# Streaming encoder step on eight cores: weight transfers of two ring slots, memory keys and values in pieces, reordered start and openings

## The chip, the cores and the metric

One Trainium2 chip; the program runs on 8 of its cores at once. Each core has its own TensorE (PE), VectorE (DVE), ScalarE (ACT), GpSimd (POOL) and SyncE (SP), and 16 DMA engines of its own; cores 0 to 3 sit on one die, 4 to 7 on the other. The metric is the device time in microseconds of the slowest core, the median of several runs.

## The reference, cut to what matters

Two requests (1024 prompt frames, 32 sample frames) go through two layers that share one set of weights. All arithmetic is float32.

```python
h = rms_norm(x, g)                                   # layer 0
proj = h @ w_in_even                                 # u | q | k | v
y_a = s5_mixer(u, ...)                               # diagonal state space, scan, gated
y_b = swa_attention(rope(q), rope(k), v, past_k, past_v, sinks)
x = x + concat([y_a, y_b]) @ w_out_even
B, C, z = split(rms_norm(x, g) @ w_in_odd, 3)        # layer 1 has this in place of the above
x = x + (B * conv3(C * z)) @ w_out_odd
# both layers then:
x = x + cross_attention(rms_norm(x, g), mem_k, mem_v, wq, wo)     # 256 memory tokens
up = rms_norm(x, g) @ ffn_w_up                       # gate | value, 2 x 2816 columns
x = x + (silu(conv3(gate)) * value) @ ffn_w_down
y = rms_norm(x, g_final)
```

The memory's keys and values are projected from `mem_prompt` for both layers and are outputs as well; the sample request reads cached ones.

## The kernel before

Each core keeps 106 prompt frames (100 of its own and 6 of halo) and the 32 sample frames as columns, `X` [128, 8, 138], the 1024 features in 8 tiles of 128. Only the state space's input `u` is computed for all frames on every core, over the whole context `XC`, in four column chunks of 128, 320, 320 and 290 frames.

**Weights.** Every core reads every weight from memory in blocks of 128 by 1024 numbers (512 KB). Four blocks are held (`WU`), the other 244 stream through a ring `W` of `RING` = 6 slots, in the order that `stream_order()` writes out. SP issues one transfer per block (`block_at`, L1283), in order; block n goes to slot n % 6 and waits until block n - 6 has been used up (`w_used`). PE takes the blocks with `weights()`, which waits for that slot's `w_loaded`. `columns()` multiplies a block with 8 tiles of the input, `rows()` adds 8 output tiles, `closing_rows()` does the last two blocks of a sum, bank by bank, and counts both as used at its end.

**Order of PE.** `schedule()` writes the first part out as a list of steps: four `u` chunks (`inputs_u`, L949), with memory key and value units (`kv_unit`, `v_pair`, one or two blocks each) as filling, then `project`, `transposes`, six steps of window attention (`scores`, `turned`, `values`) with the state space's products between them, the read-out and the gate. Then come `cross(0)`, `ffn(0)`, `mixer`, `cross(1)`, `ffn(1)` and the final norm. In the feed-forward one step f takes three blocks: gate, value, and the down block of f - 2.

**Start.** ACT squares the tiles of a context chunk (L1491) and POOL adds them up (`summed`, L1329 and L1332); PE sums the result over partitions with a product by `ONES` (L965), ACT makes the reciprocal root (`rstd`), and DVE scales each `u` product by it (`spread`, L417) while it also computes the state space's parameters. `spread` frees the PSUM bank that the product sat in; six banks serve 16 products.

**Norms.** At each of five norms DVE adds the closed sum to `X` (L693) and makes `XG` in three groups of tiles, xg0 to xg2 (L699); PE's first block of the next stage waits for each group in turn. ACT squares, POOL folds the squares (L1402, L1405), PE totals them.

**Memory keys and values of other origin.** POOL issues their loads: `KB0` (two of 1 MB, L1409, after `within`), layer 1's own keys and values `KVA[1]` back from memory (two of 1 MB, L1414), and `KB1` (two of 1 MB, L1419, after output blocks 0 and 4 of `cross(0)`).

Of the kernel before, what the change touches and what calls it, by code (L numbers as in the profile page):

```python
# [17 lines left out]
P = 128  # L18
# [60 lines left out]
def schedule():  # L79
# [81 lines left out]
def build(nc, a):  # L161
    with ExitStack() as ctx:
# [141 lines left out]
        w_ld = [sem(f"w_loaded{s}") for s in range(RING)]  # L304
# [54 lines left out]
        def _(dv):  # L359
# [342 lines left out]
            def cross(l, h0):  # L702
                q, v, ac, te = f"x{l}", cv[l], ca[l], cp[l]
                def blend(i, nm):

                    dv.wait_ge(kv_ld[l][i], 16 * (1 + l))
# [124 lines left out]
        def _(pe):  # L831
            taken = [0]

            def weights(name):
# [5 lines left out]
                pe.wait_ge(w_ld[n % RING], 16 * (n // RING + 1))  # L840
# [3 lines left out]
            def columns(name, out, rhs, opens=None):  # L844


                w = weights(name)
                for k in range(KT):
                    if opens and k % 3 == 0:
                        pe.wait_ge(*nv[opens].at(f"xg{k // 3}"))  # L850
# [90 lines left out]

            def inputs_u(c):
# [3 lines left out]
                for t in range(4):  # L946
# [12 lines left out]
                    if t == (3, 2, 1, 1)[c]:  # L959
                        pe.wait_ge(xsum, KT * (c + 1))  # L960
                        if c == 1:
                            pe.wait_ge(xrs, 1)
                        if c > 1:
                            pe.wait_ge(kv_copy, 2 * c - 2)
                        pe.matmul(PS[:, 7, 0:PCH[c].stop - s0], ONES[:], ACC[:, c % 2, 0:PCH[c].stop - s0], start=True, stop=True).then_inc(xtot, 1)  # L965
# [43 lines left out]
            def turned(j):  # L1009

                if j >= 1:
                    pe.wait_ge(*aa.at(f"yb{j - 1}"))
                for kv, x in enumerate("ab"):
# [13 lines left out]
            def transposes():  # L1027
# [3 lines left out]
                for ri in range(2):  # L1031
                    for tq in range(4):
                        n = 4 * ri + tq
                        if n >= 2:
                            pe.wait_ge(par_act, n)
                        for t in range(4):
                            mm = pe.transpose(PS[:, 4 + n % 2, t * P:(t + 1) * P], (PR, PI)[ri][:, 4 * tq + t].rearrange("p i c -> p (i c)"), IDENT[:])
# [97 lines left out]
            def cross(l, prev, h0):  # L1135
                q, v, ac, te = f"x{l}", cv[l], ca[l], cp[l]

                def query(j):
                    if j >= 2:
                        pe.wait_ge(*v.at(f"q{j - 2}"))  # L1140
                    columns(("wq", l, j), PS[:, 3 + j % 2, h0:RW], xg(h0), q if j == 0 else None)

                def scores(h):
                    if h == 0:
                        pe.wait_ge(kv_copy, 24)
                        pe.wait_ge(kv_ld[l][0], 16 * (1 + l))
# [35 lines left out]
                def values(h):  # L1182
                    if h == 0:
                        pe.wait_ge(kv_copy, 32)
                        pe.wait_ge(kv_ld[l][1], 16 * (1 + l))
# [28 lines left out]
                query(0)  # L1214
                total(q, h0)
                for j in (1, 2, 3):
# [26 lines left out]
            def ffn(l, prev, h):  # L1243
                q, v = f"f{l}", fv[l]
                for f in range(FT):
                    if f < FT:
                        for c, b, was, h1 in (("gate", 3, "ge", h), ("val", 5, "hv", h + 2)):
                            if f >= 2:
                                pe.wait_ge(*v.at(f"{was}{f - 2}"))
                            columns(("up", l, f, c), PS[:, b + f % 2, h1:RW], xg(h1), q if f == 0 and c == "gate" else None)  # L1250
                            if f == 0 and c == "gate":
                                total(q, h)
# [7 lines left out]
            def mixer(h):  # L1260
                v = mv
                for o in range(KT + 1):
                    if o < KT:
                        for c, b, was, lag, h1 in (("c", 3, "c", 1, h), ("z", 4, "cz", 1, h), ("b", 5 + o % 2, "yb", 2, h + 2)):
                            if o >= lag:
                                pe.wait_ge(*v.at(f"{was}{o - lag}"))
                            columns(("mix", o, c), PS[:, b, h1:RW], xg(h1), "c1" if o == 0 and c == "c" else None)
                            if o == 0 and c == "c":
                                total("c1", h)
                    if o:  # L1270
# [11 lines left out]
        def _(sp):  # L1282
            def block_at(n):  # L1283

                if n >= RING:
                    sp.wait_ge(w_used, n - RING + 1)
                sp.dma_start(W[:, n % RING, :], a["w"][n + HELD]).then_inc(w_ld[n % RING], 16)
# [6 lines left out]

            sp.dma_start(WU[0][:, 0:4 * P], a["w"][0][:, 0:4 * P]).then_inc(wu_ld[0], 16)
            context_at(0, 0)
            sp.dma_start(WU[0][:, 4 * P:], a["w"][0][:, 4 * P:]).then_inc(wu_ld[4], 16)
            context_at(0, 1)
# [7 lines left out]
            block_at(1)  # L1306
# [4 lines left out]
            for n in range(2, len(ORDER) - HELD):  # L1311
# [8 lines left out]
        def _(pool):  # L1320
# [16 lines left out]
            summed(0)  # L1337
# [509 lines left out]
```

## Time and profile before

| | us |
|---|---|
| three timed runs, median (lowest to highest) | 675.16 (673.65 to 675.6) |
| the profiled execution's own time | 675.92 |
| its span on the slowest core (core 7) | 673.9 |
| spans of the eight cores | 663.9 to 673.9 |

The span runs from the first to the last instruction of a core; some 2 us of the execution's time lie around it. The profile is of one execution; all windows below are in microseconds from the start of a core's span, and the rows are core 7's where no other core is named. A matmul of float32 numbers appears as two records, so a block of 8 products counts "x16".

### The profile page before, as it was taken

The page shows a single profiled execution, that of the slowest core. Times are in us where ns is not written, and L with a number is a line of the kernel's source. Part 1 is how long each engine was busy: PE and PEld are TensorE (multiplying, and loading weights), DVE is VectorE, ACT ScalarE, POOL GpSimd, SP SyncE. Part 2 cuts the span into 40 slices and gives each one's busy share as a digit, 9 for nine tenths or more (in the row PEclk, how much of TensorE's full clock was granted, in tenths as well). Part 3 has the DMA queues.
Part 4 walks back from the last instruction along what each step waited for, and adds up shares of the span by engine and source line. Part 5 has one row for each costly group of instructions (what it writes and reads, how often), then busy time and mean ns, then how long its engine had stood idle before and what let it go on. Part 6 is the DMA issues. An engine that isn't in the chain of part 4 may idle for free.

```text
span 673.9 us, 12330 instructions; the slowest of 8 cores (663.9 to 673.9 us)
## 1 busy us (share of the span) xinstructions
PE 651.0 (97%) x5038; PEld 598.6 (89%) x5038; DVE 338.7 (50%) x985; ACT 120.0 (18%) x363; POOL 106.5 (16%) x129
## 2 busy tenths in 40 slices
PE   7799999999999999997999999999999999999997
PEld 7577868777888899987999999999999899999996
DVE  3689977465799702512433333453345143444444
ACT  1412000433310023120211111110011221111112
POOL 1758423104780001001000000000000010000000
PEclk8799999999999999997999999999999999999999
DMA  8971279996447798839888888878897378889882
GB/s 233 305 225 48 83 232 251 148 283 214 135 115 216 252 308 242 272 99 291 263 289 284 283 284 283 281 248 287 281 286 239 104 253 284 291 287 303 282 304 87
DMA packets 49719, 159.28 MB, mean 236 GB/s; under 512 B 6656, under 2 KB 13328, under 8 KB 48528
## 3 DMA queue, kind: packets, MB, share of 16 engines
q1 hardware_dynamic: 40512, 136.26, 63.4%
q0 software_dynamic: 3280, 15.29, 9.1%
q10 hardware_dynamic: 5872, 6.96, 3.6%
q8 instruction: 40, 0.66, 0.4%
q14 instruction: 15, 0.12, 0.1%
HBM read 150.06 MB, written 9.35 MB: 237 GB/s over the span
## 4 chain that ended last, share of the span: by engine, by line
PE 88%; DMA 5%; DVE 2%; ACT 1%; POOL 1%; issue 1%; SPq 0%; ACTq 0%; POOLq 0%; DVEq 0%
PE PS L851 45%; PE PS L859 16%; PE PS L957 8%; PE PS L913 7%; DMA W<-in_w 3%; PE PS L874 2%; DMA WU<-in_w 2%; PE PS L1190 1%; PE PS L898 1%; PE PS L1152 1%; DVE X L693 1%; DVE XG L699 1%; PE PS L1049 1%; PE PS L1016 1%; PE PS L1129 1%
## 5 line engine op out<-in xcount | busy, mean ns | idle before, releaser
L851 PE MATMUL PS<-XG,W 128*128 128x136 f32 (+3 forms) x2048 | 248.0, 278 | 2.4 <-DVE XG L699 2.3
L851 PEld LDWEIGHTS PS<-XG,W 128*128 128x128 f32 x2048 | 241.2, 189 | 4.2 <-DVE XG L699 3.4
L859 PE MATMUL PS<-HID,W 128*128 128x136 f32 (+2 forms) x768 | 95.3, 277 | 0.0
L859 PEld LDWEIGHTS PS<-HID,W 128*128 128x128 f32 x768 | 91.2, 189 | 0.0
L773 DVE TENSOR_TENSOR G<-PS,RSTD 128x106 f32<-128x106 f32 (+1 forms) x44 | 11.7, 267 | 127.9 <-PE PS L851 122.5
L957 PE MATMUL PS<-XC,WU 128*128 128x320 f32 (+2 forms) x256 | 63.1, 408 | 3.1 <-DMA XC<-in_ctx 2.1
L957 PEld LDWEIGHTS PS<-XC,WU 128*128 128x128 f32 x256 | 46.8, 205 | 18.3 <-issue 4.2
L851 PE MATMUL PS<-MR,W 128*128 128x256 f32 x256 | 57.8, 382 | 0.0
L851 PEld LDWEIGHTS PS<-MR,W 128*128 128x128 f32 x256 | 47.9, 190 | 8.2 <-issue 1.2
L913 PE MATMUL PS<-W,MR 128*128 128x256 f32 x224 | 49.6, 381 | 0.0
L913 PEld LDWEIGHTS PS<-W,MR 128*128 128x128 f32 x224 | 42.2, 190 | 8.1 <-issue 2.5
L1631 ACT ACTIVATE STG<-G 128x2 f32<-128x2 f32 x52 | 10.8, 207 | 211.6 <-DVE G L756 211.6
L1402 POOL TENSOR_TENSOR SQ<-SQ 128x414 f32<-128x414 f32 (+2 forms) x5 | 4.5, 903 | 268.6 <-ACT SQ L1582 268.6
L762 DVE SCALAR_TENSOR_TENSOR TAP<-G,COL,TAP 128x138 f32<-128x138 f32 (+2 forms) x104 | 37.5, 360 | 3.7
L693 DVE TENSOR_TENSOR X<-X,PS 128x414 f32<-128x414 f32 (+7 forms) x18 | 9.5, 528 | 45.1 <-PE PS L874 43.2
L859 PE MATMUL PS<-XO,W 128*128 128x138 f32 (+1 forms) x192 | 22.8, 280 | 0.9 <-ACT XO L1624 0.9
L859 PEld LDWEIGHTS PS<-XO,W 128*128 128x128 f32 x192 | 22.4, 190 | 1.4 <-ACT XO L1624 1.4
L1332 POOL TENSOR_TENSOR ACC<-ACC,SQX 128x320 f32<-128x320 f32 (+2 forms) x28 | 22.2, 791 | 4.0 <-POOL ACC L1329 0.2
L1639 ACT ACTIVATE SG<-TAP 128x138 f32<-128x138 f32 (+1 forms) x44 | 14.0, 318 | 34.7 <-DVE TAP L762 34.7
L1582 ACT ACTIVATE SQ<-X 128x414 f32<-128x414 f32 (+7 forms) x18 | 9.1, 507 | 55.3 <-DVE X L697 41.5
L851 PE MATMUL PS<-XC,W 128*128 128x140 f32 (+1 forms) x96 | 17.8, 341 | 0.0
L851 PEld LDWEIGHTS PS<-XC,W 128*128 128x128 f32 x96 | 13.9, 189 | 3.6
(299 smaller groups left out, 709.7 us busy)
## 6 DMA issues: line engine op xcount, KB each, us to landing
W<-in_w SPq DMA_DIRECT2D x244, 512.0 KB, 5.6
KVB<-in_smemkv POOLq DMA_DIRECT2D x4, 1024.0 KB, 10.3
XC<-in_ctx SPq DMA_DIRECT2D x4, 640.0 KB, 15.4
scratch_uj<-UJ ACTq DMA_DIRECT2D x4, 532.0 KB, 12.1
UG<-scratch_uj POOLq DMA_DIRECT2D x8, 266.0 KB, 14.9
out_memkv<-KVS ACTq DMA_DIRECT2D x8, 256.0 KB, 8.4
TMR<-scratch_tm POOLq DMA_DIRECT2D x1, 2048.0 KB, 9.3
WU<-in_w SPq DMA_DIRECT2D x3, 512.0 KB, 10.0
```

Source lines behind the costliest of these rows:

```text
L693: dv.tensor_tensor(x, x, PS[:, b, 0:w * RW].rearrange("p (o t) -> p o t", o=w)[:, :, h:], ALU.add).then_inc(add[prev], 1)
L762: dv.scalar_tensor_tensor(out=TAP[:, e, h:], in0=g[:, j + h:j + ROW], scalar=col(wname, j * width + f), in1=TAP[:, e, h:], op0=ALU.mult, o ...
L773: dv.tensor_tensor(G[:, e, 2 + h:2 + AW], PS[:, 3 + e, h:AW], RSTD[:, h:AW], ALU.mult).then_inc(*v.next(f"ga{f}"))
L851: mm = pe.matmul(out, w[:, k * P:(k + 1) * P], rhs(k), start=k == 0, stop=k == KT - 1)
L859: mm = pe.matmul(acc(o, h), w[:, o * P:(o + 1) * P], x, start=first and o % 3 == 0, stop=closes is not None, skip_group_check=True)
L874: mm = pe.matmul(acc(o, h), w[:, o * P:(o + 1) * P], x, start=False, stop=w is wb, skip_group_check=True)
L913: mm = pe.matmul(PS[:, b, m * NMEM:(m + 1) * NMEM].rearrange("p (u c) -> p u c", u=2), MR[:, k, m * P:(m + 1) * P], both[:, :, k * P:(k + ...
L957: mm = pe.matmul(PS[:, (n + 2) % 6, 0:cols], WU[t][:, k * P:(k + 1) * P], XC[:, k, s0:s0 + cols], start=k == 0, stop=k == KT - 1)
L1332: pool.tensor_tensor(ACC[:, c % 2, 0:cols], ACC[:, c % 2, 0:cols], SQX[:, k % 4, 0:cols], ALU.add).then_inc(xsum, 1)
L1582: act.activation(SQ[:, 3 * b:3 * b + w, h:], X[:, 3 * b:3 * b + w, h:], ACT.Square).then_inc(*na[q].next(f"sq{b}"))
L1631: act.activation(STG[:, i, 0:2, o], G[:, e, AW:AW + 2], ACT.Copy).then_inc(*done.next(f"sa{o}"))
L1639: act.activation(SG[:, f % 2, h:], TAP[:, f % 2, h:], ACT.Silu).then_inc(*fa[l].next(f"silu{f}"))
```

## The change

1. **Weights.** SP issues 122 transfers, each of two neighbouring slots. The pair of blocks n and n + 1 waits until blocks n - 6 and n - 5 are both used. Three semaphores, one for each pair of slots, take the place of six.
2. **Start.** The first context chunk's two transfers move from SP's queue to the head of ACT's, and the gain vector from ACT's to SP's. POOL's first sum no longer waits for the last held weight block, and precedes the issue of five small loads. PE's total of chunk 0 stands after the first product of chunk 1.
3. **Attention.** The key and value units are dealt out differently, same number in all, so that two stand between `values(0)` and `turned(1)`. `transposes` goes round four PSUM banks in place of two.
4. **Openings.** `opening_columns()` takes the first two blocks behind a norm together: six products on xg0, six on xg1, four on xg2, then the total.
5. **Memory keys and values.** `KB0` is loaded in eight pieces of 256 KB, each after one more key or value block; `KVA[1]` and `KB1` in sixteen pieces of 256 KB, one after each gate block f = 3 to 18 of `ffn(0)`.

```diff
+        s += kv(1 if i in (1, NT) else 2) + ([("values", i - 1)] if i else []) + kv(2 if i == 1 else 0)
-        s += kv(3 if i == 0 else 2 if i < NT else 1) + ([("values", i - 1)] if i else [])
...
-                pe.wait_ge(w_ld[n % RING], 16 * (n // RING + 1))
+                pe.wait_ge(w_ld[n % RING // 2], 16 * (n // RING + 1))
...
+            def opening_columns(opens, name_a, out_a, rhs_a, name_b, out_b, rhs_b):
+                wa, wb = weights(name_a), weights(name_b)
+                for k in (0, 3):
+                    for w, out, rhs in ((wa, out_a, rhs_a), (wb, out_b, rhs_b)):
+                        if w is wa:
+                            pe.wait_ge(*nv[opens].at(f"xg{k // 3}"))
+                        for j in range(k, k + 3):
+                            pe.matmul(out, w[:, j * P:(j + 1) * P], rhs(j), start=j == 0, stop=False)
+                pe.wait_ge(*nv[opens].at("xg2"))
+                for w, out, rhs in ((wa, out_a, rhs_a), (wb, out_b, rhs_b)):
+                    for j in (6, 7):
+                        mm = pe.matmul(out, w[:, j * P:(j + 1) * P], rhs(j), start=False, stop=j == 7)
+                    mm.then_inc(w_used, 1)
...
-                    if t == (3, 2, 1, 1)[c]:
...
+                    if (c, t) == (1, 0):
+                        chunk_total(0)
+                    if c and t == (0, 2, 1, 1)[c]:
+                        chunk_total(c)
...
-                        if n >= 2:
-                            pe.wait_ge(par_act, n)
+                        if n >= 4:
+                            pe.wait_ge(par_act, n - 2)
...
+                            mm = pe.transpose(PS[:, (4, 5, 2, 3)[n % 4], t * P:(t + 1) * P], (PR, PI)[ri][:, 4 * tq + t].rearrange("p i c -> p (i c)"), IDENT[:])
...
-                    sp.wait_ge(w_used, n - RING + 1)
-                sp.dma_start(W[:, n % RING, :], a["w"][n + HELD]).then_inc(w_ld[n % RING], 16)
+                    sp.wait_ge(w_used, n - RING + 2)
+                sp.dma_start(W[:, n % RING:n % RING + 2, :], a["w"][n + HELD:n + HELD + 2].rearrange("n p b -> p n b")).then_inc(w_ld[n % RING // 2], 16)
...
-            pool.wait_ge(wu_ld[3], 16)
+            summed(0)
...
+                for p in range(4):
+                    pool.wait_ge(w_used, NTH[KV_UNITS[22 + 4 * i + p]] + 1)
+                    pool.dma_start(KB0[:, i, 512 * p:512 * p + 512], a["smemkv"][i][:, 512 * p:512 * p + 512]).then_inc(kv_ld[0][i], 16)
...
+            for f in range(16):
+                i, p = f // 8, f % 4
+                cols = slice(512 * p, 512 * p + 512)
+                pool.wait_ge(w_used, NTH["up", 0, f + 3, "gate"] + 1)
+                if f // 4 % 2:
+                    pool.dma_start(KB1[:, i, cols], a["smemkv"][2 + i][:, cols]).then_inc(kv_ld[1][i], 16)
+                else:
+                    pool.dma_start(KVA[1][i][:, cols], a["memkv"][2 + i][:, cols]).then_inc(kv_ld[1][i], 16)
```

PE's start, before (L957 are the `u` products, L965 the total of a chunk):

```order
L957 MATMUL PS<-XC,WU_70 128x128 x8
L957 MATMUL PS<-XC,WU_71 128x128 x8
L965 MATMUL PS<-ACC,ONES 128x128
L957 MATMUL PS<-XC,WU_120 128x320 x8
L957 MATMUL PS<-XC,WU_99 128x320 x8
```

The same place after (L978 are the products, L961 the total):

```order
L978 MATMUL PS<-XC,WU_70 128x128 x8
L978 MATMUL PS<-XC,WU_71 128x128 x8
L978 MATMUL PS<-XC,WU_120 128x320 x8
L961 MATMUL PS<-ACC,ONES 128x128
L978 MATMUL PS<-XC,WU_99 128x320 x8
```

The total of chunk 0 has moved behind one product of 320 columns.

POOL's loads from the end of the state space's products to the norm ahead of the mixer, before (SQ is the fold at a norm; the first pair of folds belongs to `cross(0)`, the second to `ffn(0)`, the third to the mixer):

```order
L1409 DMA KVB_125<-in_smemkv 128x2048 x2
L1414 DMA K_123<-out_memkv 128x2048
L1414 DMA V_124<-out_memkv 128x2048
L1402 TENSOR_TENSOR SQ<-SQ 128x414
L1405 TENSOR_TENSOR SQ<-SQ 128x276
L1419 DMA KVB_126<-in_smemkv 128x2048 x2
L1402 TENSOR_TENSOR SQ<-SQ 128x414
L1405 TENSOR_TENSOR SQ<-SQ 128x276
L1402 TENSOR_TENSOR SQ<-SQ 128x3x136
```

And after:

```order
L1431 DMA KVB_125<-in_smemkv 128x512 x8
L1422 TENSOR_TENSOR SQ<-SQ 128x414
L1425 TENSOR_TENSOR SQ<-SQ 128x276
L1422 TENSOR_TENSOR SQ<-SQ 128x414
L1425 TENSOR_TENSOR SQ<-SQ 128x276
L1445 DMA K_123<-out_memkv 128x512 x4
L1443 DMA KVB_126<-in_smemkv 128x512 x4
L1445 DMA V_124<-out_memkv 128x512 x4
L1443 DMA KVB_126<-in_smemkv 128x512 x4
L1422 TENSOR_TENSOR SQ<-SQ 128x3x136
```

The loads of layer 1's keys and values, 4 MB, have moved from the gate and `cross(0)` into `ffn(0)`.

## Rows read from the trace of the kernel before

**Rows 1.** The page's head.
```profile
span 673.9 us, 12330 instructions; the slowest of 8 cores (663.9 to 673.9 us)
```

**Rows 2.** What PE waited for: us in total, times, longest.
```profile
PE PS L965 <- POOL ACC L1332: 4.1, 1, 4.1
PE PS L874 <- DMA W<-in_w: 3.0, 1, 3.0
PE PS L851 <- DVE XG L699: 2.3, 6, 0.6
...
PE PS L1016 <- ACT YB L1530: 0.8, 1, 0.8
PE PS L1037 <- ACT BT L1535: 0.6, 3, 0.3
PE PS L898 <- DMA W<-in_w: 0.6, 1, 0.6
```

**Rows 3.** Cores: span and mean granted TensorE clock as a share of full speed.
```profile
core 1: 663.9 us, clock 0.993
...
core 7: 673.9 us, clock 0.987
```

**Rows 4.** PE's timeline at the start: start, us, line, shapes, records.
```profile
12.74 5.65 PE L957 MATMUL PS<-XC,WU 128*128 128x128 f32 x48 [1.00 <-DVE WU L381]
22.52 0.80 PE L965 MATMUL PS<-ACC,ONES 128*128 128x128 f32 x2 [4.13 <-POOL ACC L1332]
...
39.30 4.47 PE L957 MATMUL PS<-XC,WU 128*128 128x320 f32 x16
```

**Rows 5.** The same timeline on core 0, first chunk.
```profile
13.84 8.17 PE L957 MATMUL PS<-XC,WU 128*128 128x128 f32 x48 [1.70 <-DVE WU L381]
```

**Rows 6.** DVE's timeline: first scaling of chunk 0, first scaling of chunk 2.
```profile
24.17 0.68 DVE L417 TENSOR_TENSOR UJ<-PS,RS 128x128 f32<-128x128 f32 x2 [4.46 <-ACT RS L1499]
...
77.62 1.37 DVE L417 TENSOR_TENSOR UJ<-PS,RS 128x320 f32<-128x320 f32 x2
```

**Rows 7.** The chain that ended last: start, us, what; last chunk, and both feed-forwards.
```profile
83.75 7.81 PE PS L957 x32
...
331.26 3.74 PE PS L851 x32
...
652.63 3.63 PE PS L851 x32
```

**Rows 8.** Windows: length, busy us per engine, granted clock, DMA share, GB/s.
```profile
300.00:316.00 16.00, 13.05 (x86) 12.87 (x85) 2.22 (x5) 0.55 (x1) 0.53 (x1) 0.79 0.98 299
309.00:316.00 7.00, 6.74 (x32) 6.77 (x33) 2.22 (x5) 0.55 (x1) 0.00 (x0) 0.55 0.97 317
340.00:420.00 80.00, 80.00 (x689) 80.00 (x688) 31.61 (x131) 9.02 (x43) 0.00 (x0) 1.00 0.84 286
```

**Rows 9.** PE's timeline, closing rows of `cross(0)`: core 7, then core 1.
```profile
309.26 6.97 PE L874 MATMUL PS<-XO,W 128*128 128x138 f32 x32 [2.95 <-DMA W<-in_w]
...
302.14 3.93 PE L874 MATMUL PS<-XO,W 128*128 128x138 f32 x32
```

**Rows 10.** Line L1287, issue to landing of one block: windows 340:420, then 560:640.
```profile
DMA to landing us min/median/max: 4.2/5.2/6.9
...
DMA to landing us min/median/max: 4.7/5.6/6.8
```

**Rows 11.** Line L1287, window 441.2:442, two blocks issued back to back.
```profile
L1287 SPq DMA_DIRECT2D W<-in_w x2: 328/378/429, 441.3 to 441.6; - x2
...
DMA to landing us min/median/max: 4.3/4.7/5.2
```

**Rows 12.** The same two blocks on core 3, window 440.9:441.8.
```profile
L1287 SPq DMA_DIRECT2D W<-in_w x2: 328/1044/1759, 441.0 to 441.4; - x2
...
DMA to landing us min/median/max: 4.0/5.5/7.0
```

**Rows 13.** POOL's timeline, the first load of `KB1` in `cross(0)`.
```profile
297.20 0.57 POOL L1419 DMA_DIRECT2D KVB<-in_smemkv  x1 [28.35 <-PE PS L859]
```

More of the change, by code:

```diff
@@ L301, in col @@
             return COL[:, c:c + w]
-        w_ld = [sem(f"w_loaded{s}") for s in range(RING)]
+        w_ld = [sem(f"w_loaded{s}") for s in range(RING // 2)]
         w_used, wu_ld, w_gain = sem("w_used"), [sem(f"u_weights_loaded{t}") for t in range(HELD + 1)], sem("w_times_gain")
@@ L940, in rotate, with chunk_total @@
                 pe.matmul(PS[:, bank, 0:w], ROT[:], QR[:, slot, 0:w], start=True, stop=True).then_inc(*pp.next(x))
+            def chunk_total(c):
+                pe.wait_ge(xsum, KT * (c + 1))
+                if c == 1:
+                    pe.wait_ge(xrs, 1)
+                if c > 1:
+                    pe.wait_ge(kv_copy, 2 * c - 2)
+                n = PCH[c].stop - PCH[c].start
+                pe.matmul(PS[:, 7, 0:n], ONES[:], ACC[:, c % 2, 0:n], start=True, stop=True).then_inc(xtot, 1)
             def inputs_u(c):
@@ L1012, in turned @@
                     pe.wait_ge(*aa.at(f"yb{j - 1}"))
+                else:
+                    pe.wait_ge(par_act, 9)
                 for kv, x in enumerate("ab"):
@@ L1212, in out @@
                     rows(("wo", l, k), XO[:, k, h0:], k == 0, h0)
-                query(0)
+                opening_columns(q, ("wq", l, 0), PS[:, 3, h0:RW], xg(h0), ("wq", l, 1), PS[:, 4, h0:RW], xg(h0))
                 total(q, h0)
-                for j in (1, 2, 3):
+                for j in (2, 3):
                     query(j)
@@ L1245, in ffn @@
                 for f in range(FT):
-                    if f < FT:
+                    if f == 0:
+                        opening_columns(q, ("up", l, 0, "gate"), PS[:, 3, h:RW], xg(h), ("up", l, 0, "val"), PS[:, 5, h + 2:RW], xg(h + 2))
+                        total(q, h)
+                    else:
                         for c, b, was, h1 in (("gate", 3, "ge", h), ("val", 5, "hv", h + 2)):
@@ L1249, in ffn @@
                                 pe.wait_ge(*v.at(f"{was}{f - 2}"))
-                            columns(("up", l, f, c), PS[:, b + f % 2, h1:RW], xg(h1), q if f == 0 and c == "gate" else None)
-                            if f == 0 and c == "gate":
-                                total(q, h)
+                            columns(("up", l, f, c), PS[:, b + f % 2, h1:RW], xg(h1))
                     if 2 <= f < FT:
@@ L1266, in mixer @@
                                 pe.wait_ge(*v.at(f"{was}{o - lag}"))
-                            columns(("mix", o, c), PS[:, b, h1:RW], xg(h1), "c1" if o == 0 and c == "c" else None)
                             if o == 0 and c == "c":
+                                opening_columns("c1", ("mix", 0, "c"), PS[:, 3, h:RW], xg(h), ("mix", 0, "z"), PS[:, 4, h:RW], xg(h))
                                 total("c1", h)
+                            elif o or c == "b":
+                                columns(("mix", o, c), PS[:, b, h1:RW], xg(h1))
                     if o:
@@ L1310, in _ @@
             context_at(3, 1)
-            for n in range(2, len(ORDER) - HELD):
+            for n in range(2, len(ORDER) - HELD, 2):
                 block_at(n)
@@ L1408, in _ @@
             for i in range(2):
-                pool.dma_start(KB0[:, i, :], a["smemkv"][i]).then_inc(kv_ld[0][i], 16)
+                for p in range(4):
+                    pool.wait_ge(w_used, NTH[KV_UNITS[22 + 4 * i + p]] + 1)
+                    pool.dma_start(KB0[:, i, 512 * p:512 * p + 512], a["smemkv"][i][:, 512 * p:512 * p + 512]).then_inc(kv_ld[0][i], 16)
+            folds("x0", 0)
+            folds("f0", 0)
             pool.wait_ge(sv_vec, mark["S"])
@@ L1428, in _ @@
         def _(act):
+            for h in range(2):
+                act.dma_start(XC[:, 4 * h:4 * h + 4, PCH[0]], a["ctx"][:, 4 * h:4 * h + 4, PCH[0]]).then_inc(x_ld[h], 16)
             act.preload_act_table_set("natural_log_exp_and_others")
-            act.dma_start(GMIX[:], a["cols"][:, 0:KT]).then_inc(gain_ld, 16)
             act.dma_start(COL[:], a["cols"]).then_inc(const_ld, 16)
```

36 lines of the change are left out of this document (9 added, 27 removed).

## The prediction

> **What bounds the kernel now.** TensorE does. I read the page's head first, then what PE waited for, then the same two things on the other cores. The span is 673.9 us on the slowest core [rows 1]; the six waits that the change touches add up to 11.4 us there [rows 2]. Two of them are long: 4.1 us for POOL's sum of squares at the start, and 3.0 us for a weight block in the closing rows of `cross(0)`. Core 1 has only 663.9 us [rows 3], with the same program. A good part of its lead lies in those closing rows: after its 3.0 us wait core 7 needs 6.97 us for 32 records that core 1 does in 3.93 [rows 9], and the granted clock over that stretch is 0.55 [rows 8], so the engine stands at the lower of its two levels (1.2 of 2.4 GHz) for most of it. A long wait is paid twice.
>
> Behind the start, PE's rows are gapless, and the second thing that matters is how close the weights run behind it. A block of the feed-forward takes 1.87 us in `ffn(0)` and 1.82 in `ffn(1)` (half of the two-block rows of the chain) [rows 7]. A block lands 5.2 us after its issue in the middle, 6.9 at most, 5.6 and 6.8 later [rows 10]. It is issued when block n - 6 is done, five blocks ahead of its use: 9.3 and 9.1 us. So weights are never late there, by over 2 us.
>
> **The change part by part.** The sum is made on core 7 against the profiled execution: span 673.9, own time 675.92, so 2.0 us outside. That execution lies 0.8 over the median of 675.16 and 0.3 over the highest of the three runs.
>
> *Start.* Chunk 0's products end at 12.74 + 5.65 = 18.4 [rows 4]. PE then waits 4.1 us for the sum. Now it does a product of chunk 1 first, 4.5 us [rows 4], and POOL has long finished, as it no longer waits for the last held weight. But the total then ends at 18.4 + 4.5 and 0.4 to 0.8 for itself, about 23.5, where it ends at 22.52 + 0.80 = 23.3 today [rows 4], and DVE's chain hangs on it: scaling starts at 24.17 [rows 6], and DVE works without a gap from there to the last chunk. The bank for the third product of the last chunk comes free with the first scaling of chunk 2, 77.62 plus 0.68, half of that row [rows 6], so at 78.3. Today PE starts that product at 83.75 [rows 7]. The gain is therefore not 4.1 us plus the slow clock behind it but at most 83.75 - 78.3 = 5.5; what is late next is DVE. On a core whose first chunk ends at 13.84 + 8.17 = 22.0 [rows 5], 3.6 later, the total and DVE's whole chain come 3.6 later too, and 1.9 is left. The new queues for context and gain may move this by some tenths either way. I take 3.5, near the middle, bounds 0 and 5.5. From here on PE is ahead again, and the gain lasts.
>
> *Attention.* With two key and value units between `values(0)` and `turned(1)` the 0.8 us wait goes; four banks take about 0.5 of the 0.6 at the transposes [rows 2]. Gain 1.3, bounds 0.6 and 1.4: ACT's copies are the next to be waited for.
>
> *Loads out of the gate and `cross(0)`.* The 0.6 us at L898 and the 3.0 at L874 [rows 2] are weights that share the engines with loads of 1 MB: in `cross(0)` one is issued at 297.20 [rows 13] and one four output blocks later, and in 300 to 316 the share is 0.98 [rows 8]. Without them the block comes in time: 3.6 us, and with the wait goes the slow clock, 6.97 - 3.93 = 3.0 [rows 9]. Gain 6.6, bounds 5 and 6.6. `KB0` in pieces meets weights that have many microseconds to spare; nothing.
>
> *Openings.* Twelve products in place of six lie ahead of xg2, six products (six eighths of 1.87, 1.4 us) more cover against waits of at most 0.6. Of 2.3 [rows 2] I take 2.1, bounds 1.5 and 2.3. Both blocks must have landed now, which one transfer sees to.
>
> Gains together: 3.5 + 1.3 + 6.6 + 2.1 = 13.5, leaving a span of 660.4.
>
> *Loads into `ffn(0)`.* Sixteen steps of three blocks now carry 256 KB more. A step lasts 3 x 1.87 = 5.6 us and moves 1.84 MB, 328 GB/s. With no other load the engines moved 286 GB/s at a share of 0.84 [rows 8], which would be 340 when full; when full beside loads of POOL they moved 299 at 0.98. At 340 the weights keep up and this costs nothing; at 299 a step takes 6.1 us, 0.55 more, 8.8 in all. I take the middle, 4.5, since the pieces are spread out where the loads of [rows 13] came whole. PE's waits are then parts of a microsecond and should not bring the clock down: the waits of 0.6 to 0.8 in [rows 2] did not.
>
> The Trainium skill, "DMA: Bandwidth & Descriptors", section "Measured (HBM→SBUF, 128 partitions, SWDGE, issued from GpSimd)", says to batch to 1 MiB or more for at least 75% of peak, lists 341 GB/s for 1 MB, and gives each of two cores that share a memory about 358. By that the step's 328 GB/s fits and this term would be zero; the row at 0.98 disagrees, at 299.
>
> *Pairs.* A pair is issued when block n - 5 is done and must be whole for block n: four blocks, 7.5 us in `ffn(0)` and 7.3 in `ffn(1)`, where it was five. No transfer of 1 MB of weights exists before, but twice two blocks go out back to back behind a norm. On core 7 the second lands 0.3 + 5.2 = 5.5 us after the first's issue [rows 11], on core 3 0.4 + 7.0 = 7.4 [rows 12]. The middle, 6.4, is in time by 0.9; the late one is late by 0.1. Mixer and `ffn(1)` have 49 pairs. If half land as late as core 3's, 0.1 each, that is 2.5 us. Bounds: zero; and 0.2 for every pair, 9.8, if the full engines' rate holds there too. SP's own saving, 122 issues of 0.33 us, is worth nothing, as SP only waits.
>
> Sum: 660.4 + 4.5 + 2.5 = 667.4, plus 2.0: **669.4 us**, 0.85% under the median. Core 1, which has neither the long weight wait nor the slow clock, comes out alike: 663.9 less about 4 for start, attention and openings, plus 7.
>
> **The rivals.** *Weights in time all the same* (A): transfers of double size keep the engines fuller, both new terms vanish, 660.4 + 2.0 = 662.4. For it: 340 GB/s worked out at the lower load. Against: 0.98 at 299. The Trainium skill's rule above gives this outcome.
>
> *The gain is eaten up* (B): the start gives 0 to 2 because DVE's chain comes later on the slowest core, and the new waits come to 10: 673 to 677. Core 0's row [rows 5] speaks for it.
>
> *Weights bind the whole back half* (C), slower: PE waits at each first block of a pair from `ffn(0)` to the end, 82 pairs. To pass 677.2 the new waits must exceed 14.8 us, 0.18 a pair; that is reached when the average pair, not the late one, takes about 7.5 us. At both upper bounds, 8.8 + 9.8, the time is 660.4 + 18.6 + 2.0 = 681. For it: the ring has one block less of lead in every step, and [rows 12]. Against: [rows 11], and that each wait gives the next pair more time.
>
> That the change does not do what it says would show as blocks waited for singly; with one semaphore for a pair this cannot be. The last piece for `cross(1)` is issued three steps and the mixer's 32 blocks ahead of its use, some 41 blocks of 1.8 us, so it is no new wait.
>
> **How the numbers follow.** A measurement of this kernel tells about 0.3% (2 us) from no change: faster is under 673.1, slower over 677.2. Forecast, 664.4 to 673.1: 0.48. A: 0.18. B: 0.19. C: 0.15. So faster 0.66, same 0.19, slower 0.15. The range of 8 in 10 takes in the forecast, most of A and B, and C's near end: 662.0 to 679.0.
>
> **What would show it.** Right: no wait for POOL's sum; the third product of the last chunk starting at 78 to 82, on DVE's scaling; no wait for weights in the closing rows of `cross(0)` and the full clock there; short waits of PE for W in `ffn(0)`, with the DMA share near 1; pairs landing in 6 to 7 us. Wrong: pairs in under 6 us and a share well under 1 there (A); waits of over 0.2 us at most pairs in `ffn(1)` (C); a chain at the start that still ends near 91 (B).

## The result, and the profile after

The changed kernel takes 693.47 us (median of four runs, 689.56 to 696.65), the kernel before 675.16 (median of three): ratio 1.0274, 95% interval 1.0203 to 1.0345. It is slower by some 18 us where 6 us of gain were forecast, and outside the range (662.0 to 679.0). In some runs part of the cores was slowed at a lower granted clock; such runs are left out of all times here, and two kernels that had no other run are read from the undisturbed cores of their profile (0 to 5 of s1_singles, 2 to 7 of h2_hole_singles) and have no time of their own.

The profile of the changed kernel is of the fastest of its four runs. Its span is 13.9 us longer than that of before, and these 13.9 are what is taken apart below; no trace holds the other 4 or so.

The page's head of the changed kernel, to set beside [rows 1]:

```profile
span 687.8 us, 12229 instructions; the slowest of 8 cores (678.0 to 687.8 us)
```

What PE waited for there, on that slowest core 4 (us in total, times, longest), to set beside [rows 2]:

```profile
PE PS L848 <- DMA W<-in_w: 6.6, 5, 2.5
PE PS L871 <- DMA W<-in_w: 6.4, 4, 2.6
PE PS L978 <- DVE UJ L417: 5.5, 1, 5.5
PE PS L978 <- DVE WU L381: 4.7, 3, 2.4
PE PS L848 <- DVE XQ L715: 2.5, 2, 1.2
PE PS L871 <- ACT XO L1649: 0.9, 2, 0.5
```

All six waits of [rows 2] are gone on this core: POOL's sum, the weight block in `cross(0)`, XG, YB, BT and the gate's weights. Three new ones stand in their place: 13.0 us for weights, 5.5 once for DVE's scaling of `u`, and 2.5 for the scaled query. A fourth has grown: the wait for the first weights times the gain (WU), 0.9 us on this core before. So the change did what its diff says, and it paid more for it elsewhere.

Where that is, stage by stage. A stage reaches from the end of one sum's closing rows to the end of the next; the ends are start plus duration of the closing rows in PE's timeline (for `ffn(0)` before, 309.26 + 6.97 = 316.2 [rows 9] and 437.37 + 3.87 = 441.2).

| stage, us | before, core 7 | after, core 4 | after, all cores |
|---|---|---|---|
| start to the last `u` product | 91.6 | 96.3 | 93.8 to 96.3 |
| to the state space's first product | 62.5 | 60.8 | 60.2 to 61.6, core 7: 70.4 |
| state space and key and value units | 82.1 | 82.1 | 82.1 |
| output rows and gate | 30.5 | 29.9 | 29.9 to 30.7 |
| `cross(0)` | 49.6 | 44.3 | 44.3 to 44.8 |
| `ffn(0)` | 125.0 | 141.5 | 134.3 to 143.6 |
| mixer | 61.0 | 59.6 | 59.6 to 61.6 |
| `cross(1)` | 43.3 | 43.8 | 43.8 to 44.3 |
| `ffn(1)` | 121.5 | 122.5 | 120.1 to 122.5 |
| final norm | 6.8 | 7.1 | 6.8 to 7.1 |

Two stages make the loss: `ffn(0)` with 16.5 us and the start with 4.7.

**`ffn(0)`.** The chain of work that ended last on core 4 (start, us, what), the closing rows that bound the stage and four of the links between them:

```profile
309.58 3.77 PE PS L886 x32
...
332.75 9.77 DMA W<-in_w
...
355.79 9.95 DMA W<-in_w
...
369.88 9.22 DMA W<-in_w
...
424.89 10.89 DMA W<-in_w
...
451.15 3.71 PE PS L886 x32
```

In the chain of before there is no transfer at all behind `cross(0)`. Here pairs of weights are links of it, each 9 to 11 us long. The line that issues the pairs (L1310), window 325:415, issue to landing, shows that this is the common case and not the exception:

```profile
L1310 SPq DMA_DIRECT2D W<-in_w x21: 367/368/371, 325.3 to 412.2; - x21
...
DMA to landing us min/median/max: 5.9/9.0/10.8
```

The median pair lands after 9.0 us (7.4 to 9.0 on the eight cores), where four blocks of lead give it 7.5. The DMA engines are busy and yet move little (length, busy us per engine, granted clock, DMA share, GB/s):

```profile
335.00:400.00 65.00, 56.34 (x459) 55.35 (x458) 21.43 (x89) 6.17 (x30) 5.29 (x10) 0.97 0.95 270
```

**The start.** On every core PE waits 5.5 us once for DVE. PE's timeline on core 7, the core of the prediction:

```profile
54.97 0.70 PE L961 MATMUL PS<-ACC,ONES 128*128 128x320 f32 x2
61.14 10.89 PE L978 MATMUL PS<-XC,WU 128*128 128x320 f32 x32 [5.47 <-DVE UJ L417]
...
87.18 7.98 PE L978 MATMUL PS<-XC,WU 128*128 128x290 f32 x32
```

The two products behind the wait take 10.89 us where two such products take 8.78 elsewhere: with the wait the granted clock fell to half for 6.8 us, on all eight cores. The wait and its clock cost 7.6 us. DVE's timeline on the same core tells why it is late:

```profile
26.64 0.68 DVE L417 TENSOR_TENSOR UJ<-PS,RS 128x128 f32<-128x128 f32 x2 [6.90 <-ACT RS L1524]
...
54.10 0.16 DVE L389 TENSOR_TENSOR AS<-AS 128x16 f32<-128x16 f32 x1
54.30 0.80 DVE L390 TENSOR_TENSOR AS<-AS 128x16 f32<-128x16 f32 x1
...
56.17 1.87 DVE L388 TENSOR_TENSOR AS<-AS 128x16 f32<-128x16 f32 x1
...
58.16 1.77 DVE L390 TENSOR_TENSOR ERP<-AS 128x16 f32<-128x16 f32 x1
...
60.35 1.38 DVE L417 TENSOR_TENSOR UJ<-PS,RS 128x320 f32<-128x320 f32 x2
```

and POOL's, what ran beside it:

```profile
47.98 0.52 POOL L1350 COPY ACC<-SQX 128x354 f32<-128x354 f32 x1 [2.44 <-ACT SQX L1516]
48.65 7.49 POOL L1353 TENSOR_TENSOR ACC<-ACC,SQX 128x354 f32<-128x354 f32 x7
56.09 5.67 POOL L1369 TENSOR_TENSOR W<-W,COL 128x1024 f32<-128x1024 f32 x3
```

An operation of DVE on 128 by 16 numbers takes 0.16 us when it is alone, 0.8 to 0.95 beside POOL's sums (7.49 / 7 = 1.07 each) and 1.8 to 1.9 beside POOL's products with the gain (5.67 / 3 = 1.89 each), as if it waited for one operation of POOL and then ran. The scalings themselves, which read one input from PSUM, are not slowed: two take 1.38 beside POOL's products. In the kernel before, the order of the two was the other way round, first in DVE's timeline, then in POOL's:

```profile
49.52 1.37 DVE L417 TENSOR_TENSOR UJ<-PS,RS 128x320 f32<-128x320 f32 x2
...
52.15 0.48 POOL L1329 COPY ACC<-SQX 128x354 f32<-128x354 f32 x1 [9.04 <-ACT SQX L1491]
```

There POOL's fourth sum began behind this scaling; now it begins at 48.0, ahead of it. DVE also starts later: its first scaling comes at 26.64, not at 24.17 [rows 6], because PE waited longer for the first weights (3.7 us in place of 1.0 on core 7). Of the 10.8 us by which the scaling of chunk 1 is late (60.35 against 49.52) 2.5 are this late start; the other 8.3 came while POOL was at work.

### The profile page after: what moved, and what is told of

Its sections match the earlier page's. It is cut to its first block, busy times and chain, and to the rows that moved or that the text cites. A ratio compares the mean times of both kernels' runs of the same rounds, so it can differ in the third digit from the quotient of the medians.

```text
span 687.8 us, 12229 instructions; the slowest of 8 cores (678.0 to 687.8 us)
## 1 busy us (share of the span) xinstructions
PE 652.1 (95%) x5038; PEld 599.2 (87%) x5038; DVE 333.9 (49%) x985; ACT 118.7 (17%) x363; POOL 117.9 (17%) x147
## 4 chain that ended last, share of the span: by engine, by line
PE 79%; DMA 13%; DVE 5%; ACT 1%; issue 1%; ACTq 0%; SPq 0%; DVEq 0%
PE PS L848 36%; PE PS L871 16%; DMA W<-in_w 11%; PE PS L925 7%; PE PS L978 6%; PE PS L886 3%; PE PS L859 2%; DMA WU<-in_w 1%; PE PS L1210 1%; PE PS L910 1%; PE PS L1172 1%; PE PS L1069 1%; PE PS L863 1%; PE PS L1024 1%; PE PS L1036 1%
## 5 line engine op out<-in xcount | busy, mean ns | idle before, releaser
L848 PE MATMUL PS<-XG,W 128*128 128x134 f32 (+3 forms) x1888 | 230.1, 279 | 9.1 <-DMA W<-in_w 6.2
L848 PEld LDWEIGHTS PS<-XG,W 128*128 128x128 f32 x1888 | 223.3, 190 | 11.5 <-DVE TAP L762 5.0
L978 PE MATMUL PS<-XC,WU 128*128 128x320 f32 (+2 forms) x256 | 64.5, 415 | 10.2 <-DVE UJ L417 5.5
L978 PEld LDWEIGHTS PS<-XC,WU 128*128 128x128 f32 x256 | 47.6, 211 | 25.6 <-DVE UJ L417 6.0
L925 PE MATMUL PS<-W,MR 128*128 128x256 f32 x224 | 49.6, 381 | 0.0
L1664 ACT ACTIVATE SG<-TAP 128x138 f32<-128x138 f32 (+1 forms) x44 | 13.9, 316 | 34.8 <-DVE TAP L762 34.8
L777 DVE TENSOR_TENSOR VR<-PS,RSTD 128x136 f32<-128x136 f32 (+1 forms) x44 | 13.1, 297 | 11.5 <-PE PS L848 8.7
```

Source lines behind the costliest of these rows:

```text
L777: dv.tensor_tensor(VR[:, e, h2:], PS[:, 5 + e, h2:RW], RSTD[:, h2:], ALU.mult).then_inc(*v.next(f"hv{f}"))
L925: mm = pe.matmul(PS[:, b, m * NMEM:(m + 1) * NMEM].rearrange("p (u c) -> p u c", u=2), MR[:, k, m * P:(m + 1) * P], both[:, :, k * P:(k + ...
L978: mm = pe.matmul(PS[:, (n + 2) % 6, 0:cols], WU[t][:, k * P:(k + 1) * P], XC[:, k, s0:s0 + cols], start=k == 0, stop=k == KT - 1)
L1664: act.activation(SG[:, f % 2, h:], TAP[:, f % 2, h:], ACT.Silu).then_inc(*fa[l].next(f"silu{f}"))
```

## The experiments

Theory L: the 4 MB put into `ffn(0)` are more than the DMA engines can move beside the weights. Rival P: the pairs, with four blocks of lead in place of five, make the weights late. Theory D for the start: POOL's sum, moved forward, holds DVE up. Times are set against the kernel before on the same chip.

**Single transfers** (s1_singles).

```diff
...
-                sp.dma_start(W[:, n % RING:n % RING + 2, :], a["w"][n + HELD:n + HELD + 2].rearrange("n p b -> p n b")).then_inc(w_ld[n % RING // 2], 16)
+                sp.dma_start(W[:, n % RING, :], a["w"][n + HELD]).then_inc(w_ld[n % RING], 16)
...
```

> The changed kernel with one part undone: weights come in 244 transfers of 512 KB again, everything else as changed. Theory L (the 4 MB of keys and values put into ffn(0) ask for more than the DMA engines move there, whatever the size of a weight transfer): the stretch from ffn(0)'s total to the mixer's, 125.2 us before and 134 to 144 after, stays at 131 or more, and the time at 688 to 694. Rival P (what makes the weights late is the pair, which leaves four blocks of lead in place of five): the stretch falls to 125 to 128 and the time to 677 to 683. In between, both have a share, read from the stretch.

`ffn(0)` took 126.0 to 135.7 us on cores 0 to 5, 130.6 in the mean, against 138.8 with pairs. Mixer and `ffn(1)` fell to 59.6 and 120.1 on all of them. Both have a share. Of the same windows as above, core 4, first the window's row:

```profile
335.00:400.00 65.00, 58.85 (x491) 57.53 (x491) 22.65 (x95) 6.49 (x31) 5.36 (x10) 1.00 0.98 294
```

then the queues (packets, MB, share of 16 engines; q1 carries SP's weights, q0 POOL's pieces):

```profile
q1 hardware_dynamic: 4491, 16.38, 76.9%
q0 software_dynamic: 806, 2.62, 21.2%
```

The weights move at 16.38 MB / (0.769 x 65 us) = 328 GB/s of the engines' time, the pieces at 190. A piece of 256 KB costs the engines 1.4 us, not the 0.8 that its size would cost at the weights' rate.

**Pairs alone** (b1_pairs): the kernel before with the same edit the other way round.

> The kernel before with the pairs alone: 122 transfers of 1 MB, nothing else. Theory L: without other loads the pairs come in time, 673 to 678, and ffn(0)'s stretch keeps its 125.2 us. Rival P: waits for weights in ffn(0), the mixer and ffn(1) too, and longer ones in the closing rows of cross(0), 682 or more.

680.26, ratio 1.0094 (1.0059 to 1.0128): slower, above what theory L allowed and below what P did. `ffn(0)` took 125.2 to 129.0, 126.6 in the mean against 125.2, so pairs without other loads are nearly in time there. The loss lies where other traffic is in flight: the attention stage up to 68.3 us (62.5 before), output rows and gate up to 34.9 (30.7 in the mean before).

**Layer 1's loads back in the gate and `cross(0)`** (l1_loads_back).

```diff
-            for f in range(16):
-                pool.wait_ge(w_used, NTH["up", 0, f + 3, "gate"] + 1)
...
+            for i in range(2):
+                pool.dma_start(KVA[1][i][:], a["memkv"][2 + i]).then_inc(kv_ld[1][i], 16)
+            folds("x0", 0)
+            for i in range(2):
+                pool.wait_ge(w_used, NTH["wo", 0, 4 * i] + 1)
+                pool.dma_start(KB1[:, i, :], a["smemkv"][2 + i]).then_inc(kv_ld[1][i], 16)
```

> The changed kernel with one part undone: layer 1's own keys and values (two loads of 1 MB) are loaded in the gate and the sample's (two of 1 MB) in cross(0) again; pairs, start, attention and openings as changed. Theory L: ffn(0)'s stretch goes back to 125 to 126 us; the waits in cross(0) come back, 3 to 6 us; time 679 to 684. Rival P: ffn(0)'s stretch stays above 131 us, and the time is 690 or more, since cross(0) pays as well.

681.92 and 685.52 us, ratio 1.0152 (1.0002 to 1.0303). `ffn(0)` fell from 138.8 to 126.9 in the mean (123.8 to 131.4), `cross(0)` rose by 1.3, where waits of 3 to 6 were expected, and the stage of output rows and gate by 3.3, up to 35.1. So the 12 us need the loads; and by s1_singles some 8 of them (138.8 against 130.6) need the pairs as well.

**DVE's two scalings moved ahead** (d1_scale_early).

```diff
+            spread(1, 0)
+            spread(1, 1)
             for i in range(3):
                 o = (ERP[:, :, 1], EIP[:, :, 1]) if i == 2 else (cs, sn)
...
-            spread(1, 0)
-            spread(1, 1)
```

> The changed kernel with DVE's first two scalings of chunk 1 moved some 20 small operations forward, ahead of the squarings of the rotation; nothing else. Theory D (POOL's fourth sum, which now begins 4 us earlier, holds DVE up while it still works on those squarings, so that the scalings come at 60.3 where PE needs their banks at 55.7): PE's wait of 5.5 us and the fall of the clock behind it go, the last u product ends at 86 to 89 where it ended at 94 to 96, and the time falls by 7 to 8 us, to 684 to 686. Rival: PE only meets DVE at the next scaling, or at those of chunk 2, and less than 3 us are gained.

681.36 us, ratio 1.0115 (1.0018 to 1.0213), a fall of 12 us where 7 to 8 were expected; the start gave 7.7 of it in the mean of the cores (94.8 to 87.1), `ffn(0)` 2.2, and the rest is not explained. The last `u` product ended at 86.2 to 87.9 on all cores, where the changed kernel had 93.8 to 96.3 and the kernel before 87.8 to 91.6. PE's timeline on core 7:

```profile
54.64 0.70 PE L961 MATMUL PS<-ACC,ONES 128*128 128x320 f32 x2
55.17 8.78 PE L978 MATMUL PS<-XC,WU 128*128 128x320 f32 x32
...
79.10 7.98 PE L978 MATMUL PS<-XC,WU 128*128 128x290 f32 x32
```

No wait, the full clock, and the third product of the last chunk at 79.10.

**POOL's fourth sum later** (p1_pool_later): DVE's order is untouched, POOL alone moves.

```diff
+            pool.wait_ge(u_done, 10)
             summed(3)
```

> The changed kernel with one wait more: POOL's fourth sum of squares begins only when the second product of chunk 2 is done, near 55 us, where it began at 48; DVE's order is as changed. Theory D (POOL's operations hold DVE's small ones up, one for one): DVE's squarings of 128 by 16 numbers, 0.8 to 1.9 us each between 50 and 60, take 0.2 each again, the scaling of chunk 1 comes at 52 to 54, PE's wait of 5.5 us and the fall of the clock go, and the last u product ends at 86 to 89. Rival (DVE is late by its own order of work): the wait of PE for UJ stays above 3 us.

One time, 682.29 us; the last `u` product ended at 85.7 to 88.3. DVE on core 7:

```profile
50.51 0.17 DVE L388 TENSOR_TENSOR AS<-AS 128x16 f32<-128x16 f32 x1
...
51.41 1.37 DVE L417 TENSOR_TENSOR UJ<-PS,RS 128x320 f32<-128x320 f32 x2
...
55.46 0.96 DVE L391 TENSOR_TENSOR EIP<-PI 128x64 f32<-128x64 f32 x1
```

The same operation takes 0.17 again, and the slow ones begin with POOL's sum at 55.4. Theory D stands: it is POOL, not DVE's own list. Nor is DVE's late start enough: its first scaling comes at 26.08 here, and PE waits for no scaling. The Trainium skill, "SBUF — State Buffer", section "Who interferes with whom", states how POOL can do this: an instruction of VectorE with two SBUF inputs contends with one of GpSimd that reads SBUF, and the one that comes second is blocked until the other ends. The rows agree, 1.87 us beside 1.89.

**The loads in the idle stretch of `cross(0)`** (h2_hole_singles, h1_hole_pairs, h3_cross_open_back). While attention runs the ring is full and the engines stand idle, in the kernel before (core 1, columns as above) for 10 us:

```profile
285.00:290.00 5.00, 4.92 (x43) 3.53 (x43) 1.83 (x6) 2.37 (x8) 0.00 (x0) 1.00 0.06 23
290.00:295.00 5.00, 4.53 (x39) 4.29 (x38) 0.00 (x0) 0.62 (x2) 0.57 (x1) 1.00 0.07 26
```

All three kernels have d1's order.

```diff
+            folds("x0", 0)
+            pool.wait_ge(w_used, NTH["wq", 0, 7] + 1)
+            for i in range(2):
+                pool.dma_start(KVA[1][i][:], a["memkv"][2 + i]).then_inc(kv_ld[1][i], 16)
+            for i in range(2):
+                pool.dma_start(KB1[:, i, :], a["smemkv"][2 + i]).then_inc(kv_ld[1][i], 16)
```

> From the changed kernel: single transfers of 512 KB, DVE's two scalings moved ahead as in d1_scale_early, and layer 1's four loads of 1 MB issued together when the last query block of cross(0) is used up, where the ring is full and the DMA engines stand idle for some 12 us. Theory L with its place (the loads cost only where weights want the engines as well): no wait for weights in cross(0) over 1 us, ffn(0)'s stretch back at 125 to 126 us, the last u product at 86 to 88, spans of 657 to 662 us on all cores and a time of 660 to 665, under both kernels. Rival (a ring that has to refill behind 4 MB is late wherever they stand): 3 us or more of waits at the first output blocks of cross(0), with a fall of the clock, 667 or more.

> The same as h2_hole_singles, but with the pairs of the change. If a pair costs something wherever other loads share the engines (the attention stage with the state space's traffic, the gate with the loads for the sample), the attention stage, output rows and gate together take 3 us or more longer on most cores than with single blocks, and the time is 664 to 670. If pairs only cost beside the 4 MB in ffn(0), the two kernels agree within 2 us.

> The same as h2_hole_singles, with the openings of the two cross attentions as before (one block, then the total), those of the feed-forwards and the mixer as changed. If taking two query blocks together makes the query's scaling late, PE's wait for XQ (1.2 us) goes in both and 1.5 to 2.5 us are gained, 658 to 663. If the waits for XG that come back cost as much, it is the same within 1 us.

h2: spans of 659.0 to 665.0 on cores 2 to 7, `ffn(0)` 123.8 on five of them and 124.1 on the sixth. Weights still came late in `cross(0)`'s closing rows, 1.4 to 2.2 us on five of them: 4 MB are somewhat more than the idle stretch holds. h1, with pairs: 671.44, ratio 0.998 (0.9965 to 0.9995), 1.4 us above what was expected of a pair that costs beside other loads: the attention stage 61.3 in the mean (60.2 with single blocks), and `cross(0)` up to 51.4, with a wait of 4.11 us and the slow clock behind it. `ffn(0)` took 123.8 to 124.2. Pairs in `ffn(0)` without other loads (L1310, core 4, window 325:415):

```profile
DMA to landing us min/median/max: 5.1/5.5/6.9
```

That is 2 us ahead of need (medians of 5.5 to 6.3 on the eight cores). h3, with single blocks and the old openings of the cross attentions: 666.97, ratio 0.9912 (0.9883 to 0.9941), faster than the kernel before but 4 us over what was expected: the waits for weights behind the 4 MB stayed, 1.7 to 3.3 us. The opening itself gave 0.5 back in `cross(1)` (43.8 to 43.3) and 0.8 in `cross(0)` where no weights are late (44.3 in the changed kernel, 43.5 in k1 below), a little under the 1.5 expected.

**Pieces with long rows** (r2_rows_singles, r1_rows_pairs): same sixteen pieces at the same places in `ffn(0)`, cut across partitions. Both kernels have d1's order. The cut makes the rows four times as long and the partitions of a piece a fourth as many (32 for 128), so row length is not varied alone.

```diff
-                    pool.dma_start(KB1[:, i, cols], a["smemkv"][2 + i][:, cols]).then_inc(kv_ld[1][i], 16)
+                    pool.dma_start(KB1[part, i, :], a["smemkv"][2 + i][part, :]).then_inc(kv_ld[1][i], 16)
```

> The changed kernel with single transfers and with DVE's two scalings moved ahead; the sixteen pieces in ffn(0) are cut the other way, 32 partitions with rows of 8 KB in place of 128 partitions with rows of 2 KB. In s1_singles POOL's queue held 21% of the engines' time in 335 to 400 for 2.6 MB, some 190 GB/s, beside 328 GB/s for the weights; loads of 1 MB with rows of 8 KB ran at 328 in the hole of cross(0). If the short rows are what makes a piece dear, a step of three blocks and a piece takes 5.6 us of the engines in place of 6.2, and ffn(0)'s stretch falls from 126 to 136 us to 124 to 128. If any 4 MB beside the weights cost that much, it stays at 128 to 136.

> The same cut of the pieces with the pairs of the change, so d1_scale_early with one thing changed. There ffn(0)'s stretch was 131 to 141 us. If the engines' time for a piece is behind it, it falls to 125 to 131 and the time to 672 to 677. If a pair is late as soon as anything else is in flight, whatever its rows, it stays at 131 to 141 and the time at 678 to 684.

r2 (one time, 667.46): `ffn(0)` 123.8 to 126.0, 124.4 in the mean. Core 4, window and queues:

```profile
335.00:400.00 65.00, 64.94 (x557) 64.77 (x557) 24.84 (x103) 7.08 (x35) 5.89 (x12) 1.00 1.02 327
```

```profile
q1 hardware_dynamic: 4957, 18.05, 83.7%
q0 software_dynamic: 576, 3.15, 18.1%
```

The pieces now move at 3.15 / (0.181 x 65) = 268 GB/s, and the engines at 327 in all: with single blocks the weights and 4 MB fit into `ffn(0)`. r1 (one time, 683.71): `ffn(0)` 136.1 to 140.0, 137.7 in the mean, no better than with short rows (136.6 in d1, 138.8 in the change). Landings of its pairs on core 4, same window:

```profile
DMA to landing us min/median/max: 6.5/8.0/9.4
```

The cheaper piece brought the median from 9.0 to 8.0 on this core (8.0 to 8.6 on all), still above 7.5. r2's single blocks land no sooner, but they have 9.3:

```profile
DMA to landing us min/median/max: 5.9/8.2/9.2
```

So it is the lead that a pair lacks, by these landings; no run gave pairs a fifth block of lead. The mean of `ffn(0)` over the cores, put together:

| weights in | no loads | 16 pieces, rows of 8 KB | 16 pieces, rows of 2 KB |
|---|---|---|---|
| single blocks | 123.8 (h3) | 124.4 (r2) | 130.6 (s1) |
| pairs | 123.9 (h1) | 137.7 (r1) | 138.8 (the change) |

**A version that beats both** (k1_hole3, k2_kb0_rows): h3 with three of the four loads in the idle stretch and the fourth in four pieces of long rows in `ffn(0)`; then the eight pieces of `KB0` with long rows too.

```diff
+            for p in range(4):
+                pool.wait_ge(w_used, NTH["up", 0, 4 * p + 4, "gate"] + 1)
+                pool.dma_start(KB1[32 * p:32 * p + 32, 1, :], a["smemkv"][3][32 * p:32 * p + 32, :]).then_inc(kv_ld[1][1], 16)
...
-                    pool.dma_start(KB0[:, i, 512 * p:512 * p + 512], a["smemkv"][i][:, 512 * p:512 * p + 512]).then_inc(kv_ld[0][i], 16)
+                    pool.dma_start(KB0[32 * p:32 * p + 32, i, :], a["smemkv"][i][32 * p:32 * p + 32, :]).then_inc(kv_ld[0][i], 16)
```

> A version to beat both: h3_cross_open_back with three of the four loads in the idle stretch of cross(0), and the fourth in four pieces of 32 partitions with rows of 8 KB, one after every fourth gate block of ffn(0). Four loads took 20 us from issue to the last landing, and the output blocks waited 2.2 to 3.3 us behind them; three should be through some 3 us earlier. Expected: waits for weights in cross(0)'s closing rows under 0.5 us, ffn(0)'s stretch within 1 us of h3_cross_open_back's 123.7, spans of 655 to 660, time 659 to 663. If ffn(0) can't take even four pieces, its stretch grows by over 3 us and nothing is won.

> k1_hole3 with the eight pieces of the sample's first keys and values (loaded between 205 and 235) cut into 32 partitions with rows of 8 KB too. In k1_hole3 POOL's queue holds 17 to 26% of the engines' time in 205 to 250 for 2.1 MB, and one core then waited 4.5 us in the read-out, with a slow clock behind it (gate's weights and the state space's output were in flight as well), so that its span is 664.2 beside 656 to 659. If the short rows are the price here too, the share falls to 13 to 18%, the stretch from the output rows to the gate is 18.4 to 20 us on all cores, and the time 657 to 660. If it is the many streams at once, one or two cores still take 20 us or more there, and the time stays at 659 to 664.

k1: 660.04, ratio 0.9824 (0.9757 to 0.9892). No wait for weights is left in `cross(0)`, which takes 43.5 on every core. In the profiled execution one core lost 7 us in the read-out:

```profile
244.25 1.15 PE L1100 MATMUL PS<-CPOW,HO 64*32 64x128 f32 x30 [4.52 <-issue]
```

k2: 660.34, ratio 0.9819 (0.9802 to 0.9836). POOL's queue fell from 17.3 to 25.9% of the engines' time in the window 205:250 (k1, all cores) to 15.3 to 18.6, the stage of output rows and gate took 29.9 to 30.9 everywhere, and the cores agree:

```profile
core 0: 655.8 us, clock 0.996
...
core 2: 657.8 us, clock 0.997
...
core 7: 654.2 us, clock 0.999
```

The medians of k1 and k2 are the same. Whether the wait put down to "issue" came from the short rows is not settled: h2 and r2, with short rows, showed a core 4 to 6 us late in the same stage, but s1 and h3, with short rows too, showed no wait above 1 us there, and k2 has one of 0.97 us on core 2. What the wait was for shows better. The traces of all these kernels hold ten waits for "issue" of 0.9 us or more at this place, and each ended 1.3 to 1.6 us after the one packet in some 30 us of the queue that the profile calls "instruction"; on core 7 of k1 it is the one of the window 241.6:242.9:

```profile
q8 instruction: 1, 0.02, 5.6%
```

So PE most likely stood without instructions, whose transfer shares the engines with all else; no run tests it.

## Why the prediction was wrong, point by point

*What bounds the kernel.* Right: TensorE, with the weights close behind. That a long wait is paid twice was seen again at the start, and it was not applied to the changed kernel's own new waits.

*Start, -3.5 forecast, +4.7 measured on core 4 and +3.6 on core 7.* The total of chunk 0 ended at 25.8 on core 7, where 23.5 was worked out: with the new queues the first weights came later (DVE scaled them from 6.07 and 10.27 on, before from 4.08 and 8.85), and that cost 2.3 us, not some tenths. The step that failed is "DVE works without a gap from there to the last chunk", by which the first scaling of chunk 2 kept its 77.62. It did come at 76.5, and PE reached the third product of the last chunk only at 87.18 all the same, because of a scaling before it: that of chunk 1, at 60.35, for which PE waited 5.5 us. The durations of DVE's operations had been carried over from a trace in which POOL was at other work. When POOL's sum moves, DVE's slow operations move with it, in front of a scaling that PE needs. With that mended (d1) the last product ended at 87.1 on core 7, 4.5 us earlier than before (2.8 in the mean of the cores): the term was right in kind and size, but only for an order that the change did not have.

*Attention, -1.3.* Seven cores gained 0.9 to 2.3, and with single blocks (s1) all six gain 2.3 (62.5 to 60.2), above the bound of 1.4. Core 7 lost 7.9 there instead, to a pair that came 7.4 us late, with the clock at half behind it. Pairs were costed only from `ffn(0)` on; b1 shows the same loss up to 5.8. The state space's own transfers are in flight then, and of the weights issued between 103 and 115 the landings are, for pairs (core 7), then for single blocks (s1, core 2):

```profile
DMA to landing us min/median/max: 20.1/27.4/32.4
...
DMA to landing us min/median/max: 4.8/6.2/7.5
```

The medians of the eight cores are 11.8 to 27.4 for pairs and 5.1 to 7.6 for single blocks: beside this traffic a pair takes 1.9 to 3.6 times as long as a single block.

*Loads out of the gate and `cross(0)`, -6.6.* Right: the waits and the slow clock are gone, `cross(0)` 49.6 to 44.3 and output rows and gate 30.5 to 29.9 on core 7. Four cores had neither in `cross(0)` (43.4 before) and gained nothing there.

*Openings, -2.1 (1.5 to 2.3).* Right in kind, too small in size. The three long stages gained 1.4 each (`ffn(0)` 125.2 to 123.8, mixer 61.0 to 59.6, `ffn(1)` 121.5 to 120.1 with single blocks), more than their waits for XG; the cross attentions lost about 0.9 and 0.5, because the total behind two blocks makes the scaled query late by 1.2 us. That wait was not foreseen. Together -2.9, above the upper bound.

*Loads into `ffn(0)`, +4.5 (0 to 8.8).* With single blocks +6.8 (130.6 against 123.8): inside the bounds. The reason was half right: the engines' rate does not stop at 299 GB/s, r2 moved 327, but pieces with rows of 2 KB take 1.4 us of the engines each, 0.6 more than their bytes at the weights' rate. The rule of the Trainium skill, "DMA: Bandwidth & Descriptors", section "Measured (HBM→SBUF, 128 partitions, SWDGE, issued from GpSimd)", with 341 GB/s for 1 MB would have let the load fit. The outcome came true in r2, with blocks of 512 KB, and not in r1, with the 1 MB that the rule asks for.

*Pairs, +2.5 (0 to 9.8).* In the places named, mixer and `ffn(1)`, they cost 0.5 and 1.3 in the mean of the changed kernel (60.1 against 59.6, 121.4 against 120.1), so close to the term. The step that failed is the landing time: 6.4 us, the middle of two rows without other loads, was held against 7.5 us of lead, and the loads into `ffn(0)` were costed as if the weights were still single. Beside the pieces the median pair lands after 7.4 to 9.0 us. The two terms do not add: pairs alone cost 0.1 in `ffn(0)` (h1), loads alone 0.6 or 6.8, both together 13.9 or 15.0.

*Waits of parts of a microsecond that leave the clock alone.* Wrong: they came to 2.6 us on core 4 and 3.5 on core 1, and on five cores the clock fell in `ffn(0)`. PE was idle 13.3 of the 141.5 us on core 4; its busy time was 4.5 longer than in h1 as well, of which the clock, at half for 3.4 us, explains 1.7 at most. The rest is open.

*The rivals.* The time passed even C's 681. C was right that weights bind, wrong in the place: `ffn(0)` above all, where the pairs met the loads. B's mechanism at the start, DVE later because the first chunk ends later, came true with 2.5 us, and POOL's work added 8.3. A's condition, a rate that carries the step's 328 GB/s, was met (327 in r2), but only without pairs.

## What to carry to other kernels

A transfer's lead has to be held against its landing time under the load that will surround it, so two edits that share the DMA engines are costed together, as one case, before they are added up. When work of one engine is moved in time, look up what the neighbour that it slows will be doing then; durations from a trace belong to the overlap in which they were taken. Extra loads belong where the ring is full and the DMA engines are idle; what must run beside the weights goes in pieces that keep their rows long.

## What was not expected of the hardware

- A DVE operation of 0.16 us took 1.87 beside a POOL operation of 1.89: the small one pays the whole of the large one.
- Pieces of 256 KB with rows of 2 KB on 128 partitions moved at 190 GB/s of the engines' time, with rows of 8 KB on 32 partitions at 268, loads of 1 MB in the idle stretch at 328 (4.16 MB in 74.7% of 17 us on core 7 of h3).
- Beside the pieces larger transfers did not raise the rate. With pairs and pieces the engines show a share of 0.95 and 270 to 281 GB/s on core 4, with single blocks and long rows 1.02 and 327.
- Every wait for "issue" of 0.9 us or more in the read-out, ten of them, ended 1.3 to 1.6 us after a packet of the queue "instruction".
